# Conditioning products between the two weight slabs of a turn, in the first FFN of a decoder block

### What does this kernel compute?

```python
cond = jax.nn.silu(c)
mod = cond @ w_ada[l] + b_ada[l]
sh1, sc1, gt1, sh2, sc2, gt2, sh3, sc3, gt3 = jnp.split(mod, N_MOD, axis=-1)
h = modulate(rms_norm(x, g_ffn1[l]), sh1, sc1)
x = x + 0.5 * gt1[:, None, :] * swiglu(h, w1_a[l], w3_a[l], w2_a[l])
...
def swiglu(h, w1, w3, w2):
    return (jax.nn.silu(h @ w1) * (h @ w3)) @ w2      # D_FF = 2816
```

### What does the change do?

In a turn of the first two up stages of the first FFN, TensorE makes the conditioning products between the turn's two slabs, not behind them, and VectorE empties unit C into `mod` right after its `ada_columns`, ahead of the product of the two slabs' results.

```diff
                 else:
                     slab(here.slab + 2 * i, 0, A_, here.unit[A_] + i, h_high, h_low, KD)
-                if not isinstance(i, int):
-                    slab(here.slab + 2 * i + 1, 1, B_, here.unit[B_] + i, h_high, h_low, KD)
                 if with_ada and n < 2:
                     pe.wait_ge(ada_summed, 8 * n + i + 2)
                     take(C_, here.unit[C_] + i)
                     ada_tiles(ada_sum, 4 - n, C_)
+                if not isinstance(i, int):
+                    slab(here.slab + 2 * i + 1, 1, B_, here.unit[B_] + i, h_high, h_low, KD)
...
                         ada_columns(ada_sum, ada_raw, many * P)
+                        cols = slice(first, first + 8 * many)
+                        dve.wait_ge(ada_full, 8 * n + i + 3)
+                        dve.tensor_tensor(
+                            mod[:, cols].rearrange("p (i t) -> p i t", t=many)[:, i, :], unit[C_][:, 0:many],
+                            vt[:, B_ADA + first:B_ADA + first + 8 * many].rearrange("p (i t) -> p i t", t=many)[:, i, :],
+                            add).then_inc(unit_free[C_], 1)
                     dve.wait_ge(unit_free[A_], here.unit[A_] + i + 1)
                     dve.wait_ge(slab_used, here.slab + 2 * i + 2)
                     dve.tensor_tensor(s1[:, :], s0[:, :], unit[B_][:, :], mul).then_inc(unit_free[B_], 1)
                     dve.wait_ge(g_split, here.g + i + 1)
                     dve.tensor_tensor(g_low[:, i, :], s1[:, :], g_high[:, i, :].bitcast(F32), sub).then_inc(g_ready, 1)
                     dve.wait_ge(g_ready, here.g + i + 1)
-                    if with_ada:
-                        cols = slice(first, first + 8 * many)
-                        dve.wait_ge(ada_full, 8 * n + i + 3)
-                        dve.tensor_tensor(
-                            mod[:, cols].rearrange("p (i t) -> p i t", t=many)[:, i, :], unit[C_][:, 0:many],
-                            vt[:, B_ADA + first:B_ADA + first + 8 * many].rearrange("p (i t) -> p i t", t=many)[:, i, :],
-                            add).then_inc(unit_free[C_], 1)
```

### Where does the old version spend its time?

The page is one execution under the profiler, slowest core; times in us unless marked ns, Lnnn a source line. Parts: engine busy times, 40 slices in busy tenths (PEclk is TensorE's granted clock), DMA queues, the critical chain, the costliest instruction groups (busy, mean ns, idle before and its releaser), DMA issues.

```text
span 2477.4 us, 28094 instructions
## 1 busy us (share of the span) xinstructions
PE 2341.0 (94%) x10370; PEld 1922.3 (78%) x10370; DVE 867.5 (35%) x1219; ACT 320.3 (13%) x372; POOL 1128.2 (46%) x824
## 2 busy tenths in 40 slices
PE   6899999999999689889899999999999999999997
PEld 4788788878888467667788887887788888888886
DVE  7644123421014893777412314335311111011134
ACT  4311000000011410001200101012311001000112
POOL 2444444444445274223255644554444444444452
PEclk8999999999999898789799999999999999999998
DMA  7353133321111433223211113421111111111111
GB/s 273 102 162 117 43 102 110 116 62 44 50 40 41 118 88 82 68 82 91 55 42 43 55 51 119 144 85 43 43 51 43 50 51 47 47 51 50 39 38 68
DMA packets 256148, 185.97 MB, mean 75 GB/s; under 512 B 21268, under 2 KB 238496, under 8 KB 254944
## 3 DMA queue, kind: packets, MB, share of 16 engines
q1 hardware_dynamic: 234752, 154.52, 20.6%
q10 hardware_dynamic: 21344, 30.81, 4.1%
HBM read 163.15 MB, written 20.97 MB: 74 GB/s over the span
## 4 chain that ended last, share of the span: by engine, by line
PE 85%; DVE 6%; issue 4%; POOL 2%; ACT 1%; SPq 1%; DMA 1%; DVEq 0%; POOLq 0%; ACTq 0%; PEldq 0%
PE unit_b L494 26%; PE unit_a L494 26%; PE unit_c L494 15%; PE unit_d L494 11%; POOL w_high L464 1%; PE unit_d L733 1%; DVE sc_b L1399 1%; DVE sc_a L1399 1%; PE unit_d L731 1%; SPq L339 1%; PE unit_a L573 1%; DVE xr L1108 1%; PE unit_c L717 1%; PE unit_b L573 1%; PE unit_c L618 1%
## 5 line engine op out<-in xcount | busy, mean ns | idle before, releaser
L464 POOL TENSOR_TENSOR w_high<-raw,ones 128x512 fp32r<-128x512 f32 x408 | 572.9, 1404 | 1278.0 <-PE unit_b L494 428.0
L466 POOL TENSOR_TENSOR w_low<-raw,w_high 128x512 fp32r<-128x512 f32 x408 | 555.7, 1362 | 32.0
L494 PE MATMUL unit_a<-h_high,w_high 128*128 128x512 f32 x1008 | 315.8, 395 | 29.6 <-POOL w_low L466 28.3
L494 PE MATMUL unit_b<-h_high,w_high 128*128 128x512 f32 x1008 | 313.3, 392 | 0.0
L494 PE MATMUL unit_a<-h_low,w_high 128*128 128x512 f32 x1008 | 312.6, 392 | 0.0
L494 PE MATMUL unit_a<-h_high,w_low 128*128 128x512 f32 x1008 | 312.3, 391 | 0.0
L494 PE MATMUL unit_b<-h_high,w_low 128*128 128x512 f32 x1008 | 312.2, 391 | 0.0
L494 PE MATMUL unit_b<-h_low,w_high 128*128 128x512 f32 x1008 | 312.0, 391 | 0.0
L1156 DVE TENSOR_TENSOR s<-s,unit_b 128x1024 f32<-128x1024 f32 x44 | 53.7, 1221 | 655.7 <-PE unit_b L494 653.1
L494 PEld LDWEIGHTS unit_a<-h_high,w_high 128*128 128x128 f32 x1008 | 189.3, 190 | 70.6 <-POOL w_low L466 16.6
L494 PEld LDWEIGHTS unit_a<-h_low,w_high 128*128 128x128 f32 x1008 | 190.8, 189 | 40.3
(11 more groups left out here) (236 smaller groups left out, 2458.3 us busy)
## 6 DMA issues: line engine op xcount, KB each, us to landing
raw<-in_w_a SPq DMA_DIRECT2D x60, 512.0 KB, 4.0
raw<-in_w_b SPq DMA_DIRECT2D x60, 512.0 KB, 3.7
raw<-in_w_in SPq DMA_DIRECT2D x44, 512.0 KB, 3.8
ada_raw<-in_w_ada SPq DMA_DIRECT2D x8, 2048.0 KB, 7.9
ada_raw<-in_w_ada SPq DMA_DIRECT2D x8, 1536.0 KB, 6.9
ada_first<-in_w_ada SPq DMA_DIRECT2D x8, 1024.0 KB, 14.2
sg_kept<-s ACTq DMA_DIRECT2D x16, 512.0 KB, 2.6
s<-sg_kept ACTq DMA_DIRECT2D x16, 512.0 KB, 3.3
```

Source lines behind the costliest of these rows:

```text
L464: pool.tensor_tensor(high, raw[:, r, rows, :], one, ALU.mult).then_inc(high_split, 1)
L466: pool.tensor_tensor(w_low[:, r % 2, rows, :], raw[:, r, rows, :], high.bitcast(F32), ALU.subtract).then_inc(slab_split, 1)
L494: last = pe.matmul(unit[u][:, t], w, x[:, k, t], start=(k == 0 and part == 0), stop=(k == kts - 1 and part == 2))
```

### How fast was the old version?

| | |
|---|---|
| median of three runs | 2478.73 us (2476.75 to 2479.69) |
| profiled execution | 2479.69 us, span 2477.4 us |
| TensorE matmul busy | 2341.0 us, 94% of the span |
| GpSimd, VectorE, ScalarE busy | 1128.2, 867.5, 320.3 us |
| mean granted TensorE clock | 0.961 |
| granted TensorE clock, 238 to 249 us | 1.00 |
| granted TensorE clock, 254 to 257 us | 0.52 |

### Did it help?

The kernel now needs 0.76% more time.

The kernel after the change takes 2498.68 us, median of four runs (2495.23 to 2499.72), against 2479.21 us before: ratio 1.0076, 95% interval 1.0063 to 1.0087. It is slower by 19.5 us. The granted clock of the profiled executions is nearly the same over all, 0.960 after and 0.961 before.

What follows compares the result with a forecast made beforehand. TensorE was taken to bound the stretch where the change acts. Waits of 12 + 3 us less 10.5 us saved gave +4.5 us, less something for overlap perhaps counted too dear: 2482.5 us, range 2477 to 2489.

Steps and rivals of the forecast that it cites:

- the ends of the up stages gain 10.5 us: First two up stages' ends: waits for unit C (7.3 us) and slow down slabs (2 x 1.6 us) go, saving 10.5 us.
- each turn gains a wait for the sums: Between a turn's two slabs, TensorE waits for VectorE's column sums: 1.7 us in seven first-stage turns, 12 us.
- the second up stage pays 3 us: Second up stage: a wait of 0.4 us for the column sums in each of seven turns, 3 us.
- the clock holds through the short waits: TensorE's new short waits in the up-stage turns: no cost for a lower clock entered in the sum.
- the case above the range: Time above 2489 us if the new short waits also lowered TensorE's clock as the long ones do.
- the products only move: First two up stages: four or three conditioning products per turn move between the slabs; no work removed, no cost entered.
- the +4.5 us of the sum: Whole change: 12 us and 3 us of waits less 10.5 us saved at the up stages' ends, +4.5 us.

### Why was the prediction wrong: it had the trade, but not the size of the wait nor the clock behind it?

The main cause of the result: with the conditioning products between a turn's first slab (A) and its second (B), TensorE waits for VectorE's column sums in every turn, 16.5 us in seven turns of the first up stage and 2.2 us in the second, and TensorE's clock falls behind five of the seven waits of the first up stage, for 8.1 us more. With the same order of TensorE but the sums made one turn ahead, these waits were gone except in the second turn and the kernel took 2471.51 us, not 2498.68.

- *That the ends of the up stages gain 10.5 us, as the first down slab no longer waits for PSUM unit C and runs at full speed: right.* The two waits, 7.3 us together, are gone, and the down slabs behind them went from 12.66 and 12.80 to 10.88 us, 11.0 in all; the prediction had set them against 11.03, the time of a slab behind products. VectorE's early emptying alone, with TensorE's order as before, took 2466.34 us against 2478.98; 8.7 us of this difference lie in the stretch that the change touches.
- *That each turn gains a wait for the sums: right; its size of 1.7 us in the first up stage was wrong.* It is 16.5 / 7 = 2.36 us. That the sums ended 0.55 us too late before, and VectorE's own gain (0.27 us), were as said. The slab ends 0.93 us earlier against the sums, not 0.78, as it now has no products ahead of it and takes 10.88 us for 11.03. And the last of the eight sums now meets GpSimd's split of the next weights, which begins when the slab ends, and takes 1.65 us for 0.76, so that the sums take 8.85 us from first to last where they took 7.86. The prediction had put 0.7 us on this, from no row; it is 0.99, as the sum is held until some 0.56 us after the split's instruction ends. With 0.12 us from the last sum to the first product, 0.55 + 0.93 - 0.27 + 0.99 + 0.12 = 2.32 us of the 2.36 are told. The Trainium skill (SBUF — State Buffer, "Who interferes with whom") says that a VectorE instruction with two inputs in SBUF contends with a GpSimd instruction that reads SBUF, for ports that the two engines share under an exclusive lock. The trace agrees: in the turn read closely the sums beside a split take 1.65 to 1.81 us, those without one 0.76.
- *That the second up stage pays 3 us: nearly right.* Its waits are 2.2 us. In the turn read, the last of the smaller sums begins at 396.58 us, 0.5 us ahead of the split at 397.09, and takes 0.63 us; in the first stage the split comes first.
- *That the clock holds through the short waits: wrong, and the largest miss.* The sum had nothing for it; that the clock might fall stood only as the case above the range. From the end of slab A to the first matmul of slab B some 3.3 us pass, in which TensorE makes only eight one-column products; in five turns of seven slab B then takes some 12.66 us for 11.03, at a granted clock of 0.51 to 0.69 in its first three microseconds or so; in the other two the clock there is 1.00. With one of the eight blocks left out of the sums, six of the turns waited 0.7 us each, the granted clock behind each of these waits was 1.00 and no slab B was slow. The Trainium skill (TensorE: Matmul & The Clock Gate, "HAM oscillation — how this bites in real kernels") tells of a loop in which TensorE waits for a DMA in every turn and starts every turn at the low clock. The trace agrees in five turns of seven, with a wait for VectorE in place of one for a DMA.
- *That the products only move: wrong by 3.7 us.* That they would cost more in the new place was not in the sum. Behind a wait they take 1.05 us for 0.78 in the first stage, and 0.82 for 0.56 in the second. The place alone does not do it: with the sums made one turn ahead, the products between the slabs took 0.79 us in the turns without a wait. Before, the first product began 0.16 us ahead of the end of the slab (135.75 for 135.91 us), which a wait rules out; where the other 0.11 us come from is not shown.

The three misses are 8.1, 4.5 and 3.7 us. With the second stage 0.8 us and the gain 0.5 us better than said, they lead from the +4.5 us of the sum to +19.5, as measured.

What stays open: why two slabs B of the seven kept the full clock after waits of the same length (2.41 and 2.34 us, against 2.21 to 2.41 ahead of the other five), and why the scan stage, which the change does not touch, was 6 us shorter in one profile.

### What carries over to other kernels?

Before work is moved forward on the engine that bounds the time, look at when its input is ready, not only at whether it is late today: here the sums ended 0.55 us after the slab, which cost nothing behind the second slab and 2.36 us a turn between the two. Moving only the instruction that held a buffer (VectorE's emptying of unit C), without moving TensorE's products, kept most of the gain of the change and had none of its cost. Price a new wait of TensorE with the clock behind it, by the nearest slow slab in the trace, and take an instruction of VectorE that newly meets one of GpSimd at its long duration, not at a share.

### What did the runs show of the hardware that was not expected?

After waits of 2.36 us on average and 1.05 us of one-column products, TensorE went on at its lower clock in five turns of seven, which cost 1.63 us each. After waits of 0.7 us and the same products it kept the full clock in all of six turns.
